# Attention on one core: values as the stationary operand for two heads at a time, probabilities normalised by GpSimd

## What was changed

`pair_out(n)` replaces `head_out(h)`. It takes the values of heads 2n and 2n+1 (128x64 each) as the stationary operand, writes head 2n to PSUM partitions 0 to 63 and head 2n+1 to 64 to 127, and streams the turned probabilities of all query tiles from a key tile on. The result is the turned output of two heads, which is row block n of the operand of `w_o`; it is split straight into `a_hi` and `a_lo`. `o_n` and its turns are gone. The probabilities are multiplied by the inverse row sums on GpSimd, before TensorE turns them; `head_group` is cut into four parts that alternate with that work. `p_t` becomes two buffers, one for each head of a pair.

```diff
@@ -195,16 +196,16 @@
 
 
         sq = xh[:, 0, 0:2 * HALF].rearrange("p (a c) -> p a c", a=2)
-        nrm = xh[:, 1, 0:9 * HC * TT * HN].rearrange("p (a b c e) -> p a b c e", a=3, b=3, c=HC)
+        nrm = scratch("nrm", [P, 3, 3, HC, TT * HN], F, 89.5)
         rot = scratch("rot", [P, 2, NH, ROPE // 2], F, 81)
-        o_n = nc.alloc_sbuf_tensor_at("o_n", [P, TT, NH * VD], F, offset=base + 32 * KB)
         qk_t = scratch("qk_t", [QK, 2, 2, SEQ], F, 64)
         TRI = P * TT * (TT + 1) // 2
         tri = lambda t: slice(P * t * (t + 1) // 2, P * (t + 1) * (t + 2) // 2)
         prob = scratch("prob", [P, 2, TRI], F, 72)
-        p_t = scratch("p_t", [P, TRI], F, 82)
-        q_rot = scratch("q_rot", [P, 2, 2, TT, HN, ROPE // 2], F, 87)
-        q_trig = scratch("q_trig", [P, 4, TT, ROPE // 2], F, 91)
+        p_ts = [scratch("p_t0", [P, TT + 1, 3 * P], F, 82),
+                nc.alloc_sbuf_tensor_at("p_t1", [P, TT + 1, 3 * P], F, offset=xh_at)]
+        q_rot = ev[:, :, :].rearrange("p b (a t h e) -> p b a t h e", a=2, t=TT, h=HN)
+        q_trig = scratch("q_trig", [P, 4, TT, ROPE // 2], F, 96.25)
         hg = scratch("hg", [P, 2 * ROPE], F, 94)
         gcol = scratch("gcol", [QK, 2], F, 96)
         mask = scratch("mask", [P, SEQ], F, 92)
@@ -269,6 +270,8 @@
         pool_step = sem("pool_step")
         max_ready = sem("max_ready")
         prob_ready = sem("prob_ready")
+        sum_inverse = sem("sum_inverse")
+        norm_ready = sem("norm_ready")
         x_in = [sem(f"x_in{i}") for i in range(KT // XC)]
         id_in = sem("id_in")
         c_in = sem("c_in")
@@ -860,22 +863,25 @@
 
             def head_probs(h, t):
 
-                pe.wait_ge(prob_ready, h * TT + t + 1)
+                pe.wait_ge(norm_ready, h * TT + t + 1)
                 b = open_bank(("pt", h, t))
                 for j in range(t + 1):
                     o = P * t * (t + 1) // 2 + j * P
                     m = pe.transpose(b[:, j * P:j * P + P], prob[:, h % 2, o:o + P], ident[:, :])
                 close_bank(("pt", h, t), m)
 
-            def head_out(h):
-                b = open_bank(("o", h))
-                for t in range(TT):
-                    pe.wait_ge(*freed[bank_no[("pt", h, t)]])
-                    for j in range(t + 1):
-                        o = P * t * (t + 1) // 2 + j * P
-                        m = pe.matmul(b[:, t * VD:t * VD + VD], p_t[:, o:o + P], v_n[:, j, h, :],
-                                      start=(j == 0), stop=(j == t))
-                close_bank(("o", h), m)
+            def pair_out(n):
+
+                b = split_bank(("o_t", n))
+                for i in range(2):
+                    for t in range(TT):
+                        pe.wait_ge(*freed[bank_no[("pt", 2 * n + i, t)]])
+                for j in range(TT):
+                    for i in range(2):
+                        m = pe.matmul(b[VD * i:VD * i + VD, j * P:SEQ], v_n[:, j, 2 * n + i, :],
+                                      p_ts[i][:, :, :].rearrange("p a c -> p (a c)")[:, j * SEQ:j * SEQ + SEQ - j * P],
+                                      start=(j == 0), stop=(j == TT - 1))
+                close_bank(("o_t", n), m)
 
             for n, (q, c) in enumerate(LATENT_ORDER):
                 if n == 2 * HC - 1:
@@ -885,6 +891,7 @@
                 if n == 0:
                     turn_rows("cq_t", lambda t, k: cq[:, t, k * P:k * P + P], QR // P,
                               ready=lambda t: pe.wait_ge(cq_ready, t + 1), through_ev=True)
+            pair_split = n_split[0]
             for t in range(TT):
                 head_scores(0, t)
             for h in range(NH):
@@ -894,13 +901,11 @@
                     head_probs(h, t)
                 if h + 2 < NH:
                     head_turn(h + 2)
-                head_out(h)
-            pe.wait_ge(*freed[bank_no[("o", NH - 1)]])
-            turn_rows("o_t", lambda t, k: o_n[:, t, k * P:k * P + P], KT)
-            by_tile = turned_tiles()
-            rows_product(("w_o", 0), mla_w_o_2[0], h_hi, h_lo, KT, 0, HALF, 2, wait_t=by_tile)
+                if h % 2:
+                    pair_out(h // 2)
+            rows_product(("w_o", 0), mla_w_o_2[0], a_hi, a_lo, KT, 0, HALF, 2, wait_k=lambda k: pair_split + k + 1)
             ffn1 = xh_turner("ffn1")
-            rows_by_tile(("w_o", 1), mla_w_o_2[0], h_hi, h_lo, KT, HALF, HALF, 2, after=turn_two(ffn1[0]))
+            rows_by_tile(("w_o", 1), mla_w_o_2[0], a_hi, a_lo, KT, HALF, HALF, 2, after=turn_two(ffn1[0]))
             ffn("f3", ffn_w_gate_up_2[1], ffn_w_down_2[1], (0, FF), ffn1)
@@ -956,6 +961,10 @@
 
         def row_split(hi, lo, k):
             return lambda e: e, hi[:, k, :], lo[:, k, :]
+
+        def turned_probs(h, t):
+
+            return p_ts[h % 2][:, 0:t + 1, t * P:t * P + P] if t < TT - 1 else p_ts[h % 2][:, 1:TT + 1, 0:P]
 
         def inverse(a, c, e):
@@ -981,30 +990,60 @@
                 steps[0] += 1
                 pool.wait_ge(pool_step, steps[0])
 
-            def head_group(c):
+            def group_part(c, part):
 
                 rows = slice(HN * c, HN * c + HN)
-                pool.wait_ge(inv_made, c)
-                pool.wait_ge(k_copied, (c + 1) * TT)
+                x1, x2 = (q_n[:, :, rows, o:o + ROPE // 2] for o in (NOPE, NOPE + ROPE // 2))
+                tab = [q_trig[:, i, :, :].unsqueeze(2).to_broadcast([P, TT, HN, ROPE // 2]) for i in range(4)]
+                r = q_rot[:, 0, :, :, :, :]
+                if part == 0:
+                    pool.wait_ge(inv_made, c)
+                    pool.wait_ge(k_copied, (c + 1) * TT)
+                    for t in range(TT):
+                        pool.wait_ge(*freed[bank_no[("q_b", c, t)]])
+                    nope = k_n[:, :, rows, 0:NOPE]
+                    step(pool.tensor_tensor(nope, nope, inverse(0, c, NOPE), ALU.mult))
+                if part == 1:
+                    nope = q_n[:, :, rows, 0:NOPE]
+                    step(pool.tensor_tensor(nope, nope, inverse(1, c, NOPE), ALU.mult))
+                if part == 2:
+                    step(pool.tensor_tensor(r[:, 0, :, :, :], x2, tab[1], ALU.mult))
+                    step(pool.tensor_tensor(r[:, 1, :, :, :], x1, tab[2], ALU.mult))
+                    step(pool.tensor_tensor(x1, x1, tab[0], ALU.mult))
+                if part == 3:
+                    step(pool.tensor_tensor(x2, x2, tab[3], ALU.mult))
+                    step(pool.tensor_tensor(x1, x1, r[:, 0, :, :, :], ALU.subtract))
+                    step(pool.tensor_tensor(x2, x2, r[:, 1, :, :, :], ALU.add))
+                    rope = q_n[:, :, rows, NOPE:]
+                    pool.tensor_tensor(rope, rope, inverse(2, c, ROPE), ALU.mult).then_inc(group_rows, 1)
+
+            def normalised(h):
+
                 for t in range(TT):
-                    pool.wait_ge(*freed[bank_no[("q_b", c, t)]])
-                nope = k_n[:, :, rows, 0:NOPE]
-                step(pool.tensor_tensor(nope, nope, inverse(0, c, NOPE), ALU.mult))
-                nope = q_n[:, :, rows, 0:NOPE]
-                step(pool.tensor_tensor(nope, nope, inverse(1, c, NOPE), ALU.mult))
-                step(rope_chunk(pool, c, q_rot[:, 0, :, :, :, :], step))
-                rope = q_n[:, :, rows, NOPE:]
-                pool.tensor_tensor(rope, rope, inverse(2, c, ROPE), ALU.mult).then_inc(group_rows, 1)
-
+                    if t % 2 == 0:
+                        pool.wait_ge(sum_inverse, 2 * h + t // 2 + 1)
+                    p = prob[:, h % 2, tri(t)]
+                    o = 32 + TT * (h % 2) + t
+                    pool.tensor_scalar(p, p, st[:, o:o + 1], None, ALU.mult).then_inc(norm_ready, 1)
+
+            first_w_o = chunks_at["q_b", HC - 1, 0] + 2
             for n, (_, kn, cn, _) in enumerate(chunk_src):
                 w = kn * cn
+                if n == first_w_o:
+                    pool.wait_ge(trig_ready, 1)
+                    for part in range(TT):
+                        group_part(1, part)
+                    for h in range(2 * HN):
+                        normalised(h)
+                        group_part(2 + h // HN, h % HN)
+                if first_w_o <= n < first_w_o + TT:
+                    normalised(2 * HN + n - first_w_o)
+                if n == first_w_o + TT:
+                    for h in range(3 * HN, NH):
+                        normalised(h)
                 pool.wait_ge(hi_made, n + 1)
                 pool.tensor_tensor(w_lo[:, n % RING, 0:w], w_raw[:, n % RING, 0:w],
                                    w_hi[:, n % RING, 0:w].bitcast(F), ALU.subtract).then_inc(lo_made, 1)
-                if n == chunks_at[("q_b", HC - 1, 0)] + 1:
-                    pool.wait_ge(trig_ready, 1)
-                    for c in range(1, HC):
-                        head_group(c)
 
         @block.sync
         def _(sp):
@@ -1495,15 +1534,15 @@
                 for t in range(TT):
                     if h + 1 < NH:
                         exponentials(h + 1, t)
-                if h:
```

(45 more changed lines are left out.)

## What the kernel has to compute

```python
def causal_block_attention(q, k, v):        # q, k: 16 heads x 512 x 96; v: 16 heads x 512 x 64
    scale = 1.0 / math.sqrt(dk)
    ...
        s = jnp.einsum('bhqd,bhkd->bhqk', q_blk, k) * scale
        s = jnp.where(key_pos[None, :] <= query_pos[:, None], s, NEG_INF)
        p = jax.nn.softmax(s, axis=-1)
        return jnp.einsum('bhqk,bhkd->bhqd', p, v)
...
x = x + o.reshape(bsz, seq, N_HEADS * V_DIM) @ mla_w_o[j]
x = x + swiglu_ffn(rms_norm(x, ffn_norm[layer]), ffn_w_gate_up[layer], ffn_w_down[layer])
```

## The kernel as it stood

| what | us |
| --- | --- |
| time, median of 3 runs | 1815.95 |
| the profiled execution's own time | 1813.56 |
| its span | 1811.8 |
| PE busy in the span | 1760.3 (97%) |
| PE busy in the attention loop, 1293 to 1390 | 96.28 of 97.00 |
| DVE / ACT / POOL busy in the same stretch | 63.17 / 54.18 / 27.09 |

### Profiler output for the unedited kernel

One profiled execution on the slowest core, in us unless ns is written; L12 is line 12 of the kernel. 1 busy time (PEld: TensorE's weight loads), 2 busy tenths in 40 slices (PEclk: granted clock), 3 DMA queues, 4 the chain that ended last, 5 costly groups with the idle time before them and its releaser, 6 DMA issues.

```text
span 1811.8 us, 22254 instructions
## 1 busy us (share of the span) xinstructions
PE 1760.3 (97%) x8782; PEld 1465.3 (81%) x8782; DVE 818.2 (45%) x1446; ACT 669.2 (37%) x1128; POOL 696.5 (38%) x314
## 2 busy tenths in 40 slices
PE   8999999999999898999999999999999999999999
PEld 6887877787788677789888888888888888888887
DVE  4876999679867537414211111147665311111111
ACT  3332334143243555624321322266755333122221
POOL 5422334435434221243453444424711244344442
PEclk9999999999999898999999999999999999999999
DMA  9422324443535446322333333222200333332332
GB/s 239 104 71 82 85 77 144 125 139 117 166 111 164 138 168 212 119 93 82 103 95 93 89 104 98 82 83 74 75 1 14 93 94 93 94 104 85 102 95 80
DMA packets 242279, 189.60 MB, mean 105 GB/s; under 512 B 41472, under 2 KB 199296, under 8 KB 242176
## 3 DMA queue, kind: packets, MB, share of 16 engines
q1 hardware_dynamic: 238176, 180.33, 33.4%
q10 hardware_dynamic: 4000, 7.84, 1.3%
HBM read 168.74 MB, written 19.40 MB: 104 GB/s over the span
## 4 chain that ended last, share of the span: by engine, by line
PE 80%; DVE 14%; ACT 3%; issue 1%; DMA 1%; POOL 0%; DVEq 0%; SPq 0%; ACTq 0%
PE ps L368 11%; PE ps L370 11%; PE ps L369 11%; PE ps L394 9%; PE ps L395 9%; PE ps L396 9%; PE ps L425 3%; PE ps L427 3%; PE ps L426 3%; PE ps L876 2%; PE ps L857 2%; DVE h_b L1910 1%; DVE tmp L1906 1%; PE ps L867 1%; DVE k_s L1934 1%
## 5 line engine op out<-in xcount | busy, mean ns | idle before, releaser
L1002 POOL TENSOR_TENSOR w_lo<-w_raw,w_hi 128x1024 fp32r<-128x1024 f32 (+3 forms) x283 | 668.6, 2373 | 1080.3 <-ACT w_hi L1129 1080.2
L368 PE MATMUL ps<-a_hi,w_hi 128*128 128x512 f32 (+1 forms) x1184 | 442.4, 374 | 4.4 <-POOL w_lo L1002 4.4
L370 PE MATMUL ps<-a_hi,w_lo 128*128 128x512 f32 (+1 forms) x1184 | 440.5, 372 | 0.0
L369 PE MATMUL ps<-a_lo,w_hi 128*128 128x512 f32 (+1 forms) x1184 | 440.3, 372 | 0.0
L1129 ACT ACTIVATE w_hi<-w_raw 128x1024 fp32r<-128x1024 f32 (+3 forms) x283 | 285.0, 1019 | 215.9 <-DMA w_raw<-in_ffn_w_gate_up_dram 71.4
L368 PEld LDWEIGHTS ps<-a_hi,w_hi 128*128 128x128 f32 x1184 | 223.0, 188 | 45.5 <-issue 7.2
L370 PEld LDWEIGHTS ps<-a_hi,w_lo 128*128 128x128 f32 x1184 | 223.0, 188 | 38.8
L369 PEld LDWEIGHTS ps<-a_lo,w_hi 128*128 128x128 f32 x1184 | 223.1, 188 | 38.3
L2118 DVE TENSOR_TENSOR ev<-ps,xh 128x512 f32<-128x512 f32 x44 | 30.4, 692 | 411.9 <-PE ps L370 383.0
L394 PE MATMUL ps<-w_hi,h_hi 128*128 128x512 f32 x476 | 190.5, 400 | 7.1 <-DVE x_rows L1623 3.4
L396 PE MATMUL ps<-w_hi,h_lo 128*128 128x512 f32 x476 | 189.4, 398 | 0.0
(11 more groups left out here) (344 smaller groups left out, 2396.4 us busy)
## 6 DMA issues: line engine op xcount, KB each, us to landing
w_raw<-in_ffn_w_gate_up_dram SPq DMA_DIRECT2D x88, 512.0 KB, 3.8
w_raw<-in_w_up_dram SPq DMA_DIRECT2D x44, 512.0 KB, 3.9
w_raw<-in_ffn_w_down_dram SPq DMA_DIRECT2D x40, 512.0 KB, 3.8
w_raw<-in_w_in_dram SPq DMA_DIRECT2D x20, 512.0 KB, 4.4
w_raw<-in_w_down_dram SPq DMA_DIRECT2D x20, 512.0 KB, 4.3
s_records<-stage SPq DMA_DIRECT2D x16, 544.0 KB, 5.2
w_raw<-in_ssm_w_glu_dram SPq DMA_DIRECT2D x16, 512.0 KB, 3.7
rec<-s_records SPq DMA_DIRECT2D x12, 544.0 KB, 3.8
```

What stands on the lines that cost most here:

```text
L368: pe.matmul(bank, wh, xh_, start=first, stop=False)
L369: pe.matmul(bank, wh, xl_, start=False, stop=False)
L370: return pe.matmul(bank, wl, xh_, start=False, stop=last)
L1002: pool.tensor_tensor(w_lo[:, n % RING, 0:w], w_raw[:, n % RING, 0:w], w_hi[:, n % RING, 0:w].bitcast(F), ALU.subtract).then_inc(lo_made, 1)
```

## Measured

Run time went up by 0.58%.

| | before | changed | 
| --- | --- | --- |
| time, median, us | 1816.18 (4 runs, 1815.52 to 1817.81) | 1827.22 (4 runs, 1827.14 to 1828.97) |
| ratio to before, 95% interval | | 1.0058 [1.0046, 1.0071] |
| profiled execution, span, us | 1811.8 | 1827.2 |
| ScalarE's table load for the exponentials to the first product with `w_o`, us | 105.40 | 114.03 |
| of this: to the output product of head 1 or of the first pair | 12.31 | 16.01 |

The account below looks back on a forecast made before the run. TensorE was taken as the limit, with GpSimd's 6.0 us a head taking back part of the gain in early pairs. 10 us from the pairs plus 1 us at the end made 11 us less: 1805 us, range 1798 to 1819.

Parts of the forecast that it names:

- TensorE is the limit: Attention heads: TensorE bounds the time around the change; one head takes 6.38 us, its products with the values 2.18.
- The column halves run side by side: Output product of a pair: both heads' products overlap, 2.15 instead of 4.36 us, at most 17.6 us in eight pairs; chance 0.6.
- TensorE would want 5.3 us a head and GpSimd needs 6.0: Heads 0 to 7: GpSimd's scaling and group work limit the saving; first four pairs 0.8 us each, last four 1.7.
- GpSimd's scaling costs 3.3 us a head: Scaling of 128, 256, 384 and 512 probability columns a head, estimated from 0.73 us for 256 and 1.05 for 512.
- The end gains 4.3 us and loses 3 for head 15: After the last pair: turns of o_n (3.72 us) and 0.59 before them go, head 15's normalisation wait costs 3; 1 us left.
- The strongest way to the other side: Pairs: halves run serially, stream saves nothing, even heads stall 0.5 us each, less 1 us at the end: 1819 us; slower 0.23.

## Review

### Why the prediction missed

Forecast: 1805 us, 11 us less. Measured: 1827.2 us, 11 us more, outside the range of 1798 to 1819.

**The main cause.** The products of two heads with the values were gathered behind every second head, and with that ScalarE's queue set the period. Nothing covers any longer the time that ScalarE needs from the last scores of one head to the turned q of the next: TensorE waits 1.56 us for it in each even head. In each odd head it waits 0.93 us for the copy of the turned probabilities of the last query tile, which the new product needs from its first instruction on and the old one needed only for its last eight of twenty. A pair takes 13.60 us instead of 12.74, although its output product costs 2.3 us instead of 4.36. Two runs show it. With GpSimd's scaling left out the period stayed at 13.60 us. With ScalarE's two copies then moved ahead of its last exponential it fell to 11.90, the loop, from the first pair's product to the last one's, became 10.2 us shorter, and the kernel went from 1815.1 to 1804.3 us.

**The second cause** is the scaling on GpSimd, which weighs nearly as much. Left out, it gave back 7.9 us of the attention stretch (from ScalarE's table load for the exponentials to the first product with `w_o`), none of it from the period: 2.4 us at the first head, 4.0 us at head 15 and 1.4 us in the last product, which ran at a lower granted clock (0.63 from 1404 to 1413.3 us) behind TensorE's waits. Of the 2.4 us, 1.4 are a longer wait before the first turns (3.09 us instead of 1.73); most of the rest goes with a lower clock, which two of three runs without the scaling had there too. Without the scaling the kernel takes the time of the kernel before (ratio 0.9995, interval 0.9979 to 1.0011): the shorter way into `w_o` then pays for what the pairs lose. So ScalarE's queue took the gain, and the scaling made a loss of it. The new order alone, with the scaling kept, gave only 2.2 us of the loop, as GpSimd was then busy 61.98 of 65 us.

Step by step:

- *TensorE is the limit, and one head's products with the values fill 2.18 of 6.38 us.* Right as a reading of busy time, and the source of the error. PE was busy 96.28 of 97.00 us, but the product also filled a wait. The timeline of before had shown it: in one head the copy of the turned q ended at 1305.15 us, under the product, and the scores that need it started at 1305.82. Only some 0.7 us of slack was there, and the change took 2.18 us away in each even head. That leaves 1.5 us uncovered, close to the 1.56 measured.
- *The column halves run side by side, chance 0.6; a pair then costs 2.15 us.* Right, 2.3 us measured. With the two heads' products one after the other it took 3.83 us. The Trainium skill, TensorEngine Tiling (Array Packing), section Key Properties, states that tiles operate independently; these two times agree.
- *TensorE would want 5.3 us a head and GpSimd needs 6.0, so early pairs save 0.8 and late ones 1.7 us: 10 us.* This step failed. It set the period to the larger of two sums of work and left out the order of dependences. What the runs showed in its place is a period set by ScalarE's queue, with the two waits above: it did not move with the scaling left out, and fell to 11.90 us with ScalarE's new order. Early and late pairs took the same 13.60 us, and each lost 0.86 us. From the first pair to the last the stretch grew by 8.4 us: 6 x 0.86 = 5.2, and 3.3 between the last two pairs.
- *GpSimd's scaling costs 3.3 us a head.* Mis-sized: 4.3 us. I had read it off two-input multiplications (1.05 us for 512 columns), and the scaling of 512 columns by a column took 1.56. This did not set the period, but it is the next limit: with ScalarE's order mended and the scaling kept, the first pairs still took 13.4 us on average.
- *The end gains 4.3 us and loses 3 for head 15.* The gain is there: 7.20 us from the last product to `w_o` became 3.74, and 2.30 without the scaling. The loss was 5.5 us, so the end gave nothing. Four waits for the scaling of head 15 made 3.3 us of it (without the scaling TensorE had one wait of 0.64 us there), and most of the rest was the lower clock, 1.4 us of it in the last product. The wait at the first head was in no term of the forecast.
- *The strongest way to the other side: halves in series, and 0.5 us of stall in each even head on the chain of maximum, exponential, inverse and scaling.* The halves did run side by side, and a stall came in each even head all the same, three times as long. It was the right place for another reason: the wait of 1.56 us stayed with the scaling left out, and ended with ScalarE's copy of the turned q, behind the maximum and the exponential but not behind the inverse or the scaling.

**What stays open.** The attention stretch explains 8.6 of the 11.0 us, and what stands behind it took 1.0 us less, so about 3.4 us between the medians lie in the stretch in front, which has the same instructions. In the profiled runs it is more: the front ended at 1299.3 us in the changed kernel, at 1291.5 before, and between 1291.2 and 1293.5 in the four other variants, one of which had the same code in front. Most of these 7.8 us can be placed. At 649.5 us TensorE waited 4.99 us for ScalarE where before it waited 1.76, and the granted clock was 0.89 from 640 to 670 us, 0.94 from 740 to 770 and 0.96 from 1200 to 1240, where before it was 1.00; from 600 to 640 it was 0.87 against 0.83. From these figures I estimate 5 us for the clock (the missing share of it times the length of each window) and 3 for the wait. What set them off was not tested. The code in front does not seem to be the cause: the variant with the same code there (ScalarE's new order, scaling kept) was 4.2 us above the kernel before on its chip, which its attention stretch and its end explain (5.6 less 1.0 us).

### What to carry to other kernels

Work that is taken from a busy engine shortens the kernel only by the slack of whatever ran under it. Before summing durations, look in the timeline at when the next operand became ready, and compare that with when the engine took it. When small products are gathered into one burst, ask what each one covered in the place that it leaves. If the order of another engine's queue stands behind the wait, moving its copies ahead decides how much of a faster product is seen: it gave 10 us here, with the scaling out of the way.

### What the runs showed of the hardware

- Two fp32 products with 64-column weights in the two column halves run side by side when they alternate: 2.3 us for 16 instructions, against 3.83 us when each half's instructions stand together.
- GpSimd scales fp32 columns by a per-partition factor at 604, 924, 1244 and 1564 ns for 128, 256, 384 and 512 columns, 2.5 ns a column and about 284 ns fixed. Its two-input multiplication takes 1047 ns for 512. The Trainium skill, GPSIMD Engine Reference, section Engine selection, calls one-input work roughly line-rate. The traces here differ from that for this operation: at 512 columns it took 1564 ns, one and a half times the two-input one, and the measurement decides.
- TensorE's granted clock fell in the changed kernel at the first turns, after 3.09 us of idle, and again among the last turns, with four waits of 0.57 to 1.29 us. The mean was 0.63 in both windows, a mixture of the levels 1.2 and 2.4 GHz. The last pair's product took 3.81 us there, 2.38 us in the run without these waits. At the first turns the idle before them does not tell whether it falls: of three runs without the scaling, all with 1.73 or 1.74 us of idle there, one had 1.00 from 1295 to 1300 us and two had 0.66. It fell once inside the loop too, in the run with the halves in series: one pair had a mean of 0.90 and took 16.41 us instead of 15.12, with the same wait of 1.56 us as the pair before it.
